# A hybrid decoder layer on eight cores: two delay queues in the attention, startup units by quarters with spare matmuls, and the last tile by banks

## The chip, the cores and the metric

The kernel runs on 8 cores of one Trainium2 chip, without any exchange between them. The metric is the device time in microseconds of the slowest core. Each of the four sequences of the batch is shared by two cores: the even core runs the program of half 0 (the first 1152 tokens), the odd core the program of half 1 (the last 896 tokens, which attend to all 2048). The two programs differ in their instructions and their spans, so the time is that of the slower half.

Names of engines: PE is TensorE, DVE VectorE, ACT ScalarE, POOL GpSimd, SP the sync engine that issues most plain DMAs.

## The reference, cut to what matters

```python
h = rms_norm(x, norm_pre_w, 1e-6)
q, k, v, z_a, u_glu, z_c, ga, gc = split(h @ w_in)        # 2048 -> 11264 columns
q, k = partial_rotary(q), partial_rotary(k)               # 8 heads, two softmax maps each, 64 wide
p = softmax(mask(q k^T / 8)); a = p[0] - lam * p[1]; o = a @ v
o = rms_norm(o, subln_w, 1e-5) * 0.8 * silu(z_a);         y_attn = o @ w_o_attn
u = u[:1024] * sigmoid(u[1024:])                          # GLU
u = layer_norm(causal_depthwise_conv(u, 31 taps))
u = silu(u) * silu(z_c);                                  y_conv = u @ w_pw2 + b
m = sigmoid(ga) * y_attn + sigmoid(gc) * y_conv
out = x + rms_norm(m @ w_out, norm_post_w, 1e-6)
```

## The kernel before, in words

The activations stay in SBUF with features on the partitions: `hTo` holds the core's own tokens, `hTx` (half 1 only) the other half's, both as bf16 copies of x times the norm's weight; the token's factor R is multiplied in later, at each eviction. The input projection's weights come in 44 panels of 256 columns, each as four DMAs of 128 by 1024 that POOL issues (L164, with a cast from f32 to bf16) into `wring`, a ring of four slots. `panel(k)` asks for the panels up to k+3; a load waits until PE has finished with the slot's old panel, and POOL takes its instructions strictly in the order in which the program wrote them.

The stages, in order of time:

- Startup. x comes in three groups of about 384 tokens (288 and 320 in half 1), each in four quarters. `own_half` casts a quarter (DVE for the even quarters, ACT for the odd), `own_sq` squares it on ACT, `own_sum` adds the squares on DVE, `own_sums` adds over partitions on PE and computes the reciprocal root on DVE, `own_factors` spreads it into R. `glu_mm(cc, g)` (L649) is one unit of 32 matmuls, of panel cc and group g, and `glu_ev` evicts it. SP issues the x loads, and its third group waits for half of panel 2.
- Convolution. Each finished GLU chunk goes out to DRAM (`usc`) and back in four shifted copies (`u4`); `conv` (L693) waits for them.
- Projections for z, q and k (L770, L816), then the first values.
- Attention. `att_stream` walks over the steps of all heads: scores of the step after next (`emit_qk`, L899), exp on ACT (L905), the mask on DVE (L910), then the step's product with V (`emit_pv`, L922). A finished query slot is copied out and `finalize` appends its DVE work (L949 to L961) to one queue `late`, from which `run_late` takes 6 (half 0) or 4 (half 1) operations at each step. After a head's last slot come the root of its norm (L506 to L516) and the scaling of `zoz` (L970). Between the steps lies fill work in four parts, one for each pair of heads: the next values (`v_unit`, L770) and the conv gate (`zc_pieces`, L1021: the eviction `zv` L1028 on DVE, tanh L1029 on ACT, two products L1030 and L1032 on DVE), and in the fourth part the transposes of finished heads (`oz_turns`, L999).
- Merge. Eight pairs of panels `ga`, `gc` (L1291) with `uT` (L1295) and `ozT` (L1301). The first two panels are loaded by `f_load(0)` and `f_load(1)`, the first slice of the output weights by `wop_load(0)`; all are DMAs of POOL, written after the attention. `f_begin` transposes the last two heads.
- Output. `g_mm` (L1343) makes four banks per tile of 128 tokens; `g_out` squares all four on ACT (L1355), takes the root, scales and adds x on DVE (L1364, L1367) and stores halves.

Every wait is set by a tracker (`Trk`) from the order of the program; the engines run their own instructions in order.

## Time and profile before

| | us |
|---|---|
| median of 3 runs | 1187.24 (1183.41 to 1218.34) |
| the profiled execution, device time | 1181.25 |
| its span on the slowest core (core 6, half 0) | 1179.7 |
| its span on the cores of half 0 | 1176.5 to 1179.7 |
| its span on the cores of half 1 | 1168.9 to 1171.2 |

The profiled execution is 1.55 us longer than its span, and the three runs lie 2.2 us and more above it. Rows of the trace are of core 6 for half 0 and of core 5 for half 1. The page puts PE at 93% busy, DVE at 47%, ACT at 27%, POOL at 9%.

### The profile page before, as it was taken

Reading aid. Unit: us, or ns where it says so; the run is one execution under the profiler, and the core shown is the slowest. Engines: PE = TensorE matmul, PEld = TensorE weight load, DVE = VectorE, ACT = ScalarE, POOL = GpSimd, SP = SyncE. Lnnn points to the kernel's source line nnn. Section 1 sums busy time; section 2 is a strip of 40 time slices with the busy share of each in tenths; the row PEclk is TensorE's granted clock in tenths of the full one; section 3 lists DMA queues with packets and bytes.
Section 4 is the critical chain, followed back from the end, with each engine's and each line's share of the span. In section 5 each row is a group of like instructions: output and inputs, shape, how many; then the busy total and the mean of one; then the engine's idle time right before and its main releaser. Section 6 shows DMA issues by size and latency. Waiting matters only on the chain.

```text
span 1179.7 us, 21808 instructions; the slowest of 8 cores (1168.9 to 1179.7 us)
## 1 busy us (share of the span) xinstructions
PE 1096.0 (93%) x8042; PEld 674.0 (57%) x8042; DVE 551.1 (47%) x1290; ACT 323.7 (27%) x500; POOL 102.1 (9%) x196
## 2 busy tenths in 40 slices
PE   2699999999999998899888999999999999999995
PEld 1355556886666774577444566666666666654442
DVE  5573444426556136766677633333333333315333
ACT  3442223432101165566444311111111111102111
POOL 1111010011101100000000001101101010000000
PEclk9899999999999998899899999999999999999998
DMA  8929767554665632322142305337266183064442
GB/s 251 220 46 174 143 114 150 106 86 81 139 135 113 139 57 57 57 49 51 37 73 37 55 18 108 55 53 114 46 128 110 34 144 57 16 179 161 158 160 95
DMA packets 49792, 118.11 MB, mean 100 GB/s; under 512 B 5520, under 2 KB 11920, under 8 KB 46352
## 3 DMA queue, kind: packets, MB, share of 16 engines
q0 software_dynamic: 27648, 62.93, 32.8%
q1 hardware_dynamic: 21744, 53.53, 14.9%
q8 instruction: 69, 1.13, 0.4%
...
q10 hardware_dynamic: 288, 0.18, 0.0%
...
## 4 chain that ended last, share of the span: by engine, by line
PE 81%; DVE 9%; issue 3%; DMA 3%; ACT 3%; DVEq 0%; SPq 0%; ACTq 0%
PE ps L1291 21%; PE ps L816 11%; PE ps L1343 11%; PE ps L770 10%; PE ps L649 9%; PE ps L1301 5%; PE ps L1295 5%; PE ps L693 3%; PE ps L1021 2%; PE ps L922 2%; DMA r<-usc 2%; PE ps L899 2%; DVE zoz L970 1%; DVE r L1028 1%; DVE r L958 1%
## 5 line engine op out<-in xcount | busy, mean ns | idle before, releaser
L1291 PE MATMUL ps<-hTo,wring 128*128 128x384 bf16 x1536 | 257.5, 326 | 0.0
L1291 PEld LDWEIGHTS ps<-hTo,wring 128*128 128x128 bf16 x1536 | 150.3, 98 | 99.2
L164 POOL DMA_DIRECT2D wring<-wp x176 | 93.4, 549 | 835.9 <-PE ps L1291 242.0
L649 PE MATMUL ps<-hTo,wring 128*128 128x384 bf16 x768 | 130.9, 332 | 9.9 <-ACT hTo L545 4.2
L770 PE MATMUL ps<-wring,hTo 128*128 128x256 bf16 x1152 | 135.6, 273 | 1.2 <-PE ps L899 1.2
L1308 ACT ACTIVATE zoz<-zoz 128x384 f32<-128x384 f32 x96 | 50.0, 522 | 315.3 <-DVE zoz L1306 315.3
L816 PE MATMUL ps<-hTo,wring 128*128 128x384 bf16 x768 | 125.0, 326 | 0.0
L770 PEld LDWEIGHTS ps<-wring,hTo 128*128 128x128 bf16 x1152 | 108.6, 98 | 21.2 <-issue 8.3
L1306 DVE TENSOR_TENSOR zoz<-ps,R 128x384 f32<-128x384 f32 x96 | 53.5, 558 | 128.0 <-PE ps L1291 127.8
L649 PEld LDWEIGHTS ps<-hTo,wring 128*128 128x128 bf16 x768 | 75.6, 100 | 63.1 <-issue 16.5
L905 ACT ACTIVATE r<-ps 128x1024 bf16<-128x1024 f32 (+2 forms) x104 | 92.8, 905 | 47.6 <-PE ps L899 44.2
L816 PEld LDWEIGHTS ps<-hTo,wring 128*128 128x128 bf16 x768 | 75.1, 98 | 49.9 <-issue 0.2
L1021 PE MATMUL ps<-hTo,wring 128*128 128x384 bf16 x384 | 81.2, 349 | 10.9 <-DVE r L1028 8.8
L1310 DVE TENSOR_TENSOR zoz<-ps,zoz 128x384 f32<-128x384 f32 x48 | 26.8, 558 | 104.7 <-PE ps L1301 103.2
L922 PE MATMUL ps<-r 128*128 128x129 bf16 x720 | 65.7, 229 | 8.0 <-ACT r L946 3.7
L922 PEld LDWEIGHTS ps<-r 128*128 128x128 bf16 x720 | 51.4, 102 | 23.5 <-issue 17.8
L1343 PE MATMUL ps<-wring,r 128*128 128x512 bf16 x288 | 63.5, 379 | 0.0
L1343 PE MATMUL ps<-r 128*128 128x512 bf16 x288 | 63.5, 379 | 0.0
L1021 PEld LDWEIGHTS ps<-hTo,wring 128*128 128x128 bf16 x384 | 34.2, 102 | 41.0 <-issue 25.7
L899 PE MATMUL ps<-r 64*128 64x256 bf16 (+1 forms) x464 | 40.0, 263 | 10.8 <-ACT r L905 10.8
L1343 PEld LDWEIGHTS ps<-wring,r 128*128 128x128 bf16 x288 | 28.2, 98 | 34.0
L1343 PEld LDWEIGHTS ps<-r 128*128 128x128 bf16 x288 | 28.2, 98 | 33.9
...
## 6 DMA issues: line engine op xcount, KB each, us to landing
...
hTo<-xr SPq DMA_DIRECT2D x9, 1024.0 KB, 6.8
...
r<-wop POOLq DMA_DIRECT2D x4, 1024.0 KB, 13.8
zoz<-wop POOLq DMA_DIRECT2D x4, 1024.0 KB, 14.9
r<-wout POOLq DMA_DIRECT2D x4, 1024.0 KB, 20.5
```

Source lines behind the costliest of these rows:

```text
L164: eng.dma_start(out=it[1][0], in_=it[1][1]).then_inc(self.dsem[it[2]], 16)
L649: t.op('pe', lambda e, dc=dc, x=x: e.matmul(bank(2 * par + x, n), lhsT=w[:, dc, 128 * x:128 * x + 128], rhs=hTo[:, dc, c:c + n], start=(dc ...
L770: t.op('pe', lambda e, dc=dc: e.matmul(bank(b, 256, 256 * x), lhsT=get(dc), rhs=w[:, dc, :], start=(dc == 0), stop=(dc == 15)), reads=[box ...
L816: t.op('pe', lambda e, dc=dc: e.matmul(bank(b, n), lhsT=w[:, dc, 128 * ci:128 * ci + 128], rhs=get(dc), start=(dc == 0), stop=(dc == 15)), ...
L899: t.op('pe', lambda e, kt=kt, qo=qo, qn=qn, o=o, c=c: e.matmul(bank(pb + c, qn, o), lhsT=KT[hp][64 * c:64 * c + 64, 128 * kt:128 * kt + 12 ...
L905: t.op('act', lambda e: e.activation(out=et[:, :, 0:w], in_=src, func=AF.Exp, scale=0.125), reads=[('ps', pb), ('ps', pb + 1)], writes=[(' ...
L922: t.op('pe', lambda e, kt=kt, sub=sub, o=o, c=c, begin=begin, final=final: e.matmul(bank(4 + sub, 129, 256 * c), lhsT=et[:, c, o:o + 128], ...
L1021: t.op('pe', lambda e, dc=dc: e.matmul(bank(b, n), lhsT=w[:, dc, 128 * (cc % 2):128 * (cc % 2) + 128], rhs=get(dc), start=(dc == 0), stop= ...
L1291: t.op('pe', lambda e, dc=dc, k=k, w=w, o=o, cs=cs, c0=c0, n=n: e.matmul(o[k], lhsT=w[:, dc, cs], rhs=hTo[:, dc, HALO + c0:HALO + c0 + n], ...
L1295: t.op('pe', lambda e, fc=fc, o=o, wsl=wsl, cs=cs, c0=c0, n=n: e.matmul(o[3], lhsT=wsl[:, 1, fc, cs], rhs=uT[:, fc, 32 + c0:32 + c0 + n], ...
L1301: t.op('pe', lambda e, fc=fc, o=o, wsl=wsl, cs=cs, c0=c0, n=n: e.matmul(o[2], lhsT=wsl[:, 0, fc, cs], rhs=ozT[:, fc, c0:c0 + n], start=(fc ...
L1343: t.op('pe', lambda e, dc=dc, wsrc=wsrc: e.matmul(bank(b), lhsT=mT[:, dc, i * 128:(i + 1) * 128], rhs=wsrc[:, dc, c0:c0 + 512], start=(dc ...
```

## The change

- Attention. The single queue becomes two, `urgent` (a slot's finish) and `lazy` (the norm's root, now for two heads at once, and the scaling of `zoz`). `pump` takes from them only as long as a running estimate of DVE's time stands no more than 1 us ahead of PE's. Masks are written at the start of the next step. There are four `osb` and six `accs` buffers. In the conv gate the product with `uT` moves to POOL (`zw`), tanh and the one remaining DVE product are written one and two steps later through `zlate`. The fill is laid out by a table for each half, and two panels change places for it.
- Startup. PE starts with matmuls on tiles that are already there and whose result nobody reads (`spare`), then takes the first units by quarters of the contraction. Casts of the next group are written ahead of the roots and factors, units use three pairs of banks, and SP loads the third group after half of panel 1, with panel 2 behind it.
- Merge. The first two units' gates come ahead of `f_begin`, which uses two banks.
- End. The last tile is squared, scaled and stored bank by bank, its stores on two queues.

The loads of the merge are written where they were, after the attention. The diff, cut to its core:

```diff
-    p += [rng(C_V), rng(C_V + 256), rng(C_ZC), rng(C_V + 512), rng(C_V + 768), rng(C_ZC + 256), rng(C_ZC + 512), rng(C_ZC + 768)]
+    p += [rng(C_V), rng(C_V + 256), rng(C_ZC), rng(C_V + 512), rng(C_ZC + 256), rng(C_V + 768), rng(C_ZC + 512), rng(C_ZC + 768)]
...
-P_V = (20, 21, 23, 24)
-P_ZC = (22, 25, 26, 27)
+P_V = (20, 21, 23, 25)
+P_ZC = (22, 24, 26, 27)
...
-            self.rate = 6
+            self.fill = ((('v', 1), ('z', 0, 1)), (('v', 2), ('z', 2)), (('z', 3), ('v', 3), ('z', 4)), (('z', 5, 6, 7),))
...
-            self.rate = 4
+            self.fill = ((('v', 1), ('z', 0)), (('z', 1), ('v', 2)), (('z', 2, 3), ('v', 3)), (('z', 4, 5, 6, 7),))
...
+    def glu_mm(cc, g, base=None, quart=False, mid=None, spare=None):
...
+        for k, (d0, x) in enumerate((d0, x) for d0 in range(0, 16, step) for x in (1, 0)):
...
+            if mid and k == (3 if quart else 0):
+                mid()
+            if spare and k in (1, 3, 5):
+                spare()
...
+    def run_masks():
+        while masks:
+            v, nm = masks.pop(0)
+            t.op('dve', lambda e, v=v: e.tensor_tensor(out=v, in0=v, in1=tri.unsqueeze(1).to_broadcast([128, 2, 128]), op=ALU.mult),
+                 reads=['cb', nm], writes=[nm])
...
+    def pump():
+
+        while now['dve'] <= now['pe'] + 1.0:
+            for q in (urgent, lazy):
+                if q and q[0][1] <= now['pe']:
+                    run_first(q)
+                    break
+            else:
+                return
...
+    def run_zlate(flush=False):
+
+        while zlate:
+            zlate.pop(0)()
+            if not flush:
+                return
...
+        if si == NS - 1 and h % 2:
+            hs = (h - 1, h)
+            for f in rsqrt_ops(rstdp[:, 9 * (h - 1):9 * (h - 1) + 18], ssqp[:, 9 * (h - 1):9 * (h - 1) + 18], 18, 1.0 / 128, 1e-5,
+                               [('ssqh', x, i) for x in hs for i in range(NT)], [('rstdh', x) for x in hs]):
+                late(lazy, h - 1, 0.27, f)
...
         for n in range(len(pairs)):
+            run_masks()
             if n + 2 < len(pairs):
                 emit_qk(n + 2)
-            run_late(H.rate)
+            run_zlate()
+            pump()
             yield 1.0
...
+                run_zlate(True)
                 t.op('dve', lambda e: e.tensor_tensor(out=zv, in0=bank(b, n), in1=rv, op=ALU.mult), reads=[('ps', b)] + rn, writes=[('zt', p)])
-                t.op('act', lambda e: e.activation(out=sv, in_=zv, func=AF.Tanh, scale=0.5), reads=[('zt', p)], writes=['zs'])
-                t.op('dve', lambda e: e.scalar_tensor_tensor(out=zv, in0=sv, scalar=1.0, in1=zv, op0=ALU.add, op1=ALU.mult),
-                     reads=[('zt', p), 'zs'], writes=[('zt', p)])
-                t.op('dve', lambda e: e.tensor_tensor(out=uv, in0=uv, in1=zv, op=ALU.mult),
-                     reads=[('zt', p), ('u2T', cc, g)], writes=[('u2T', cc, g)])
+                spent('dve', 0.6)
+                t.op('pool', lambda e: e.tensor_tensor(out=zw[p][:, 0:n], in0=uv, in1=zv, op=ALU.mult),
+                     reads=[('zt', p), ('u2T', cc, g)], writes=[('zw', p)])
+
+                def tanh():
+                    t.op('act', lambda e: e.activation(out=sv, in_=zv, func=AF.Tanh, scale=0.5), reads=[('zt', p)], writes=['zs'])
+
+                def prods():
+                    t.op('dve', lambda e: e.scalar_tensor_tensor(out=uv, in0=sv, scalar=1.0, in1=zw[p][:, 0:n], op0=ALU.add, op1=ALU.mult),
+                         reads=[('zw', p), 'zs'], writes=[('u2T', cc, g)])
+                    spent('dve', 0.6)
+                zlate.extend((tanh, prods))
...
-    load_upto(2)
+    load_upto(1)
...
-    wait_for('sp', [('W', 2, 1)])
+    wait_for('sp', [('W', 1, 1)])
     for i in range(4):
         x_load(8 + i)
+    wait_for('pool', [('xs', 1)])
+    load_upto(2)
...
+    def spare(k, q):
+
+        for x in range(k):
+            t.op('pe', lambda e: e.matmul(bank(5, 256), lhsT=hTo[:, 4 * q, 0:128], rhs=hTo[:, 4 * q, 0:256], start=True, stop=True),
+                 reads=[('hTo', 0, q)], writes=[('ps', 5)], sig=(x == k - 1))
+    spare(14, 1)
+    glu_mm(0, 0, 0, quart=True)
     own_sums(0)
-    glu_mm(0, 0)
-    own_factors(0)
-    own_run(4)
-    own_run(5)
-    glu_ev(0, 0)
-    own_run(6)
-    own_run(7)
+    spare(6, 3)
...
+    glu_mm(0, 1, 2, quart=True, spare=lambda: spare(3, 3))
+    own_factors(0)
+    glu_ev(0, 0)
+    own_sum(4)
+    own_sq(6)
+    own_sum(5)
+    own_sq(7)
+    glu_mm(1, 0, 0)
+    own_sum(6)
+    own_sum(7)
+    glu_mm(1, 1, 4, mid=lambda: own_sums(1))
+    glu_ev(1, 0)
+    own_half(8)
+    own_half(9)
+    own_roots(1)
+    own_half(10)
+    own_half(11)
+    glu_mm(0, 2, 0, quart=True, mid=lambda: own_factors(1))
     glu_ev(0, 1)
-    glu_mm(1, 1)
-    glu_ev(1, 0)
-    glu_mm(2, 0)
+    glu_mm(2, 0, 2)
...
+        for what in H.fill[g]:
+            if what[0] == 'v':
+                for u in units(0, NK):
+                    fill += v_unit(what[1], u, fb)
...
+                spent('pe', 0.8)
+                pump()
                 done += 1
...
-        tb = Banks([6, 7, 4, 5])
+        tb = Banks([2, 6])
...
+                if it == 0:
+                    merge_head(0, 0, 0, 0)
+                    merge_head(1, 0, 0, 1)
+                    f_begin()
+                elif it > 1:
+                    merge_head(it, pi, ci, tg)
+                merge_tail(it, pi, ci, tg)
...
+    def g_last(i):
+
+        par = i % 2
+        b0 = 4 * par
+        t.handover([('ost', par, hh) for hh in range(2)], [('ol', k) for k in range(4)])
+
+        def ov(k):
+            return ost[par][:, 512 * k:512 * k + 512]
+        for k in range(4):
+            g_mm(i, k)
+            g_square(i, b0 + k, k)
+            if k == 3:
+                t.op('dve', lambda e: e.tensor_reduce(out=ssq2[:, i:i + 1], in_=ssq4, axis=AX.X, op=ALU.add),
+                     reads=[('ssq4', x) for x in range(4)] + ['small'], writes=[('ssq2', i)])
+            t.op('dve', lambda e, k=k: e.tensor_tensor(out=ov(k), in0=bank(b0 + k), in1=wvs[:, 512 * k:512 * k + 512], op=ALU.mult),
+                 reads=[('ps', b0 + k), 'wvs', ('ssq4', k)], writes=[('ol', k)])
+        g_root(i, [])
+        for k in range(4):
+            t.op('dve', lambda e, k=k: e.scalar_tensor_tensor(
+                out=ov(k), in0=ov(k), scalar=rstd2[:, i:i + 1], in1=xr[par][:, 512 * k:512 * k + 512], op0=ALU.mult, op1=ALU.add),
+                reads=[('xr', par), ('ol', k), ('rstd2', i)], writes=[('ol', k)])
+            t.dma(('sp', 'act')[k % 2], io["out"][i * 128:(i + 1) * 128, 512 * k:512 * k + 512], ov(k), reads=[('ol', k)], key=('outl', k))
```

GpSimd in the program of half 1, from its first panel to the first slice of output weights (`wring<-wp` are panel loads, `hTx<-wop` is `wop_load`). Before:

```order
L164 DMA wring<-wp 128x1024 x120
L164 DMA hTx<-wop 128x4096
L164 DMA wring<-wp 128x1024 x8
L164 DMA hTx<-wop 128x4096
L164 DMA wring<-wp 128x1024 x8
```

And now:

```order
L164 DMA wring<-wp 128x1024 x104
L1099 TENSOR_TENSOR r<-uT,r 128x448 x4
L164 DMA wring<-wp 128x1024 x8
L1099 TENSOR_TENSOR r<-uT,r 128x448 x12
L164 DMA wring<-wp 128x1024 x8
L164 DMA hTx<-wop 128x4096
```

Of the 120 panel loads that stood in one run, the last 8 (`f_load(0)` and `f_load(1)`) and the first slice now stand behind the last twelve products `zw` of the conv gate (L1099).

TensorE at the start of half 0 (the 128x1 and 128x128 matmuls of `small` and `r` are the sums and the factors, those with `wring` the GLU units). Before:

```order
L595 MATMUL ps<-small,r 128x1 x3
L649 MATMUL ps<-hTo,wring 128x384 x32
L613 MATMUL ps<-r,small 128x128 x3
L649 MATMUL ps<-hTo,wring 128x384 x32
L595 MATMUL ps<-small,r 128x1 x3
L649 MATMUL ps<-hTo,wring 128x384 x32
```

And now:

```order
L1146 MATMUL ps<-hTo 128x256 x14
L663 MATMUL ps<-hTo,wring 128x384 x32
L602 MATMUL ps<-small,r 128x1 x3
L1146 MATMUL ps<-hTo 128x256 x6
L663 MATMUL ps<-hTo,wring 128x384 x8
L1146 MATMUL ps<-hTo 128x256 x3
L663 MATMUL ps<-hTo,wring 128x384 x8
L1146 MATMUL ps<-hTo 128x256 x3
L663 MATMUL ps<-hTo,wring 128x384 x8
L1146 MATMUL ps<-hTo 128x256 x3
L663 MATMUL ps<-hTo,wring 128x384 x8
L622 MATMUL ps<-r,small 128x128 x3
```

The first unit no longer stands behind the sums, the second unit comes by quarters with spare matmuls (L1146) between them, and the first factors follow it.

TensorE in half 1 from the last piece of the conv gate (L1021, now L1089) to the start of the merge (`hTo,wring` x32: the gates; `uT,hTx`: the product that reads the first slice of output weights). Before:

```order
L1021 MATMUL ps<-hTo,wring 128x448 x4
L922 MATMUL ps<-r 128x129 x8
L899 MATMUL ps<-r 128x256 x4
L999 MATMUL ps<-cbs,zoz 128x128 x2
L922 MATMUL ps<-r 128x129 x24
L1291 MATMUL ps<-hTo,wring 128x448 x32
L1295 MATMUL ps<-uT,hTx 128x448 x8
L999 MATMUL ps<-cbs,zoz 128x128 x14
```

And now:

```order
L1089 MATMUL ps<-hTo,wring 128x448 x4
L955 MATMUL ps<-r 128x129 x8
L924 MATMUL ps<-r 128x256 x4
L955 MATMUL ps<-r 128x129 x8
L924 MATMUL ps<-r 128x256 x4
L1067 MATMUL ps<-cbs,zoz 128x128 x5
L955 MATMUL ps<-r 128x129 x8
L924 MATMUL ps<-r 128x256 x4
L1067 MATMUL ps<-cbs,zoz 128x128 x2
L955 MATMUL ps<-r 128x129 x24
L1389 MATMUL ps<-hTo,wring 128x448 x32
L1393 MATMUL ps<-uT,hTx 128x448 x8
```

Two more steps of scores and values stand between the last gate piece and the merge. Behind what is shown, a second unit of gates now comes ahead of the transposes of the last heads.

## Rows read from the trace of the kernel before

**Rows 1.** Spans and granted TensorE clock of the cores.

```profile
core 5: 1171.2 us, clock 0.982
core 6: 1179.7 us, clock 0.977
```

**Rows 2.** Core 6's attention: stretch, length, busy (instructions) of PE, PEld, DVE, ACT, POOL, clock.

```profile
416.00:663.00 247.00, 215.97 (x2047) 140.63 (x2048) 163.47 (x630) 134.99 (x201) 17.40 (x33) 0.93 0.28 50
500.00:570.00 70.00, 67.52 (x730) 48.58 (x726) 47.18 (x208) 45.56 (x68) 4.23 (x8) 1.00 0.26 50
```

**Rows 3.** The same of core 5.

```profile
440.00:770.00 330.00, 310.40 (x3353) 210.08 (x3347) 160.75 (x562) 203.17 (x238) 17.98 (x34) 0.98 0.23 42
540.00:690.00 150.00, 147.25 (x1652) 105.24 (x1651) 69.61 (x260) 95.55 (x111) 5.81 (x11) 1.00 0.19 38
```

**Rows 4.** Timeline of core 6: a stall in the attention.

```profile
464.53 0.52 ACT L1029 ACTIVATE r<-r 128x384 f32<-128x384 f32 x1 [7.14 <-DVE r L1028]
...
465.47 0.61 PE L899 MATMUL ps<-r 64*128 64x128 bf16 x8 [4.17 <-ACT r L905]
```

**Rows 5.** Timeline of core 5: panel and x loads, first conv store, first conv.

```profile
32.77 6.34 POOL L164 DMA_DIRECT2D wring<-wp  x12 [13.28 <-DMA r<-xf]
...
48.76 1.95 SPq L164 DMA_DIRECT2D r<-xf  x4
...
84.77 0.33 SPq L164 DMA_DIRECT2D usc<-uT  x1
...
106.87 4.90 PE L693 MATMUL ps<-r 128*32 128x448 bf16 x64 [2.15 <-DMA r<-usc]
```

**Rows 6.** Timeline of core 6: the first conv.

```profile
111.08 4.10 PE L693 MATMUL ps<-r 128*32 128x384 bf16 x96 [1.91 <-DMA r<-usc]
```

**Rows 7.** Timeline of core 5, POOL: the load of the first output-weight slice.

```profile
691.14 0.53 POOL L164 DMA_DIRECT2D hTx<-wop  x1
```

**Rows 8.** Timeline of core 5: last gate piece to the first merge unit.

```profile
765.71 0.93 PE L1021 MATMUL ps<-hTo,wring 128*128 128x448 bf16 x4
...
766.75 0.62 DVE L1028 TENSOR_TENSOR r<-ps,R 128x448 f32<-128x448 f32 x1 [1.72 <-PE ps L1021]
...
769.98 6.21 PE L1291 MATMUL ps<-hTo,wring 128*128 128x448 bf16 x32
...
776.03 1.68 PE L1295 MATMUL ps<-uT,hTx 128*128 128x448 bf16 x8
...
777.54 1.43 PE L999 MATMUL ps<-cbs,zoz 128*128 128x128 bf16 x12
...
780.19 1.67 PE L1301 MATMUL ps<-hTx 128*128 128x448 bf16 x8 [0.69 <-ACT hTx L1004]
```

**Rows 9.** Timeline of core 5: the gate's last product, on DVE.

```profile
768.87 0.62 DVE L1032 TENSOR_TENSOR uT<-uT,r 128x448 bf16<-128x448 bf16 x1
```

**Rows 10.** Timeline of core 6, POOL: two panels and a slice issued together.

```profile
756.17 2.11 POOL L164 DMA_DIRECT2D wring<-wp  x4 [41.07 <-PE ps L1291]
...
761.37 0.53 POOL L164 DMA_DIRECT2D zoz<-wop  x1 [0.48 <-PE ps L1301]
```

**Rows 11.** DMA issues of core 6 (KB each, us to landing): slices at 761.37, 714.57.

```profile
zoz<-wop POOLq DMA_DIRECT2D x1, 1024.0 KB, 15.7
r<-wop POOLq DMA_DIRECT2D x1, 1024.0 KB, 13.7
```

**Rows 12.** Timeline of core 6: last gate piece to the first merge unit.

```profile
662.07 0.55 DVE L1028 TENSOR_TENSOR r<-ps,R 128x384 f32<-128x384 f32 x1
...
662.92 5.36 PE L1291 MATMUL ps<-hTo,wring 128*128 128x384 bf16 x32
...
668.12 1.46 PE L1295 MATMUL ps<-uT,r 128*128 128x384 bf16 x8
```

**Rows 13.** Timeline of core 5: the last tile's square and last addition.

```profile
1160.13 1.88 ACT L1355 ACTIVATE uT<-ps 128x2048 bf16<-128x2048 f32 x1 [11.46 <-PE ps L1343]
...
1166.84 1.23 DVE L1367 TENSOR_TENSOR hTo<-hTo 128x1024 f32<-128x1024 f32 x1
```

288 lines of the change are left out of this document (160 added, 128 removed).

## The prediction

> **What bounds the kernel now.** I read the spans of the cores first. Half 0 ends last, at 1179.7, and half 1 is 8.5 us behind it, at 1171.2 [rows 1]. The time is that of the slower half, so each part is worked out for both. PE is the engine that bounds: in undisturbed stretches it is idle for 2.75 of 150 us in half 1 [rows 3] and for 2.48 of 70 in half 0 [rows 2], at a granted clock of 1.00. So I looked for the places where it is worse than that, and there are four: the start, the attention, the step into the merge, and the last tile.
>
> **Start.** In half 1 the first convolution can't begin until the first GLU chunk has been out to DRAM and back: the store is issued at 84.77, PE starts on the copies at 106.87, having waited for them [rows 5]. Half 0 begins its convolution at 111.08 in the same way [rows 6]. So what counts is how much sooner the first GLU chunk is done, and that needs all three groups of x. SP issues the third at 48.76, after half of panel 2. It now goes after half of panel 1, four 128x1024 loads sooner. POOL issues from 32.77 on, and 16 us for some six loads makes 2.7 us a load: up to 10.7 us sooner. The other end is VectorE, whose casts, roots and factors for the third group still stand in one line; I bound that gain from below by 3. Half 1: **-8** (-3 to -11). Half 0, whose store hangs on three groups of 384 in the same line and whose conv begins 4.2 us later: -10 (-4 to -13). The spare matmuls run on data that is there before the first panel; where PE is idle anyway they cost nothing. If the panel were already there they would cost their own time: the 29 up to the end of the second unit are some 3.2 us, as 128x256 bf16 columns at the merge's rate (6.21 us for 32 of 448 [rows 8], 0.43 ns a column). That is inside the range.
>
> **Attention.** In half 0, from 416 to 663, PE is busy for 215.97 of 247 us at a clock of 0.93 [rows 2]. It idles for 31.0 us; at the undisturbed share (2.48/70 = 0.0354) it would idle for 8.7. Excess 22.3. The lost clock is 216 x 0.07 = 15.1. The most that can be had is 37. One stall shows what happens: the eviction `zv` and its tanh stand behind the queued norm work, ACT waits 7.14 us for DVE, and the scores wait 4.17 for the exp behind that tanh [rows 4]. The change takes on this order directly: tanh is written a step after `zv`, and queue work goes only when DVE has time by the estimate. I take -30 (-20 to -37). In half 1, from 440 to 770, PE idles for 19.6 of 330 us [rows 3]; at 0.0183 (2.75/150) it would be 6.0, so 13.6 in excess, and the clock at 0.98 costs 310 x 0.02 = 6.2. Together 20 at most; **-15** (-8 to -19).
>
> **Step into the merge.** This is where I expect the change to give time back. `zw` is a new product on POOL, and POOL takes its instructions in order. The eight loads of `f_load(0)` and `f_load(1)` and the slice of `wop_load(0)` are still written after the attention, thus now behind the last `zw`. Before, nothing of POOL's stood there: half 1 issued that slice at 691.14 [rows 7], 79 us before the first merge gates at 769.98 [rows 8]. Now:
>
> - The last gate piece ends on PE at T (before: 765.71 + 0.93 = 766.64), `zv` starts 0.1 later and takes 0.62 [rows 8], then `zw`. No row shows a product on POOL. From below its price is the same product on DVE, 0.62 [rows 9]; from above I allow four times that, 2.5. I take 1.2, nearer to the row. With hand-overs of 0.1 the loads start at t0 = T + 2.1.
> - The rows have the same burst once, two panels and a slice issued together: from 756.17 to the slice at 761.37 [rows 10], which lands 15.7 later [rows 11]: t0 + 20.9. With the 13.7 of the other slice [rows 11] it is t0 + 18.9.
> - The merge gates began 3.34 after T (769.98 - 766.64). Two steps and some transposes now stand between, 2.4 more: A = T + 5.8. So t0 = A - 3.7, and the slice is there at A + 17.2.
> - The first product that needs it came 6.05 after the gates' start (776.03 - 769.98 [rows 8]). PE therefore waits about 11.2 (9.1 by the other slice), for the panel first and then for the slice.
> - After such an idle stretch I add 2 (1 to 3) for a lower clock. Of the present 1.2 us of gap ahead of `ozT` at 780.19, behind transposes that start at 777.54 and take 1.43 [rows 8], the second unit's gates now fill what there is: -1.2.
>
> Half 1: **+12** (+8 to +15). In half 0 the gates follow the last piece directly (`zv` 662.07, gates 662.92, product 668.12 [rows 12]): t0 is about A, so the slice comes at A + 21 and PE waits 21 - 5.2 = 15.8; with +2 and -2.5, +15.3 (+12 to +19). What hides these loads otherwise is gone: the fill has ended, and everything PE still has is behind that slice.
>
> The Trainium skill would price the product itself: "GPSIMD Engine Reference" (section 3.1, Elementwise) gives some 2.6 cycles per element for two inputs on GpSimd, about 1.96 times VectorE's time. By that page of the Trainium skill an estimate for 448 columns is 1.0 to 1.2 us, no other sum than mine; no run here shows it.
>
> **End.** PE's last work is followed by an 8 us chain: one square over 2048 columns from 1160.13 (1.88 us), root, scalings, the last addition from 1166.84 (1.23 us) [rows 13]. By banks, three of the four squares and the first scalings go under the matmuls of later banks, and the last pass is 512 columns instead of 1024 ahead of its store: 1.88 x 3/4 = 1.4 saved on the square, about 0.6 on the last addition, and some 1.4 of the scaling pass now ahead of the root. Both halves: **-3.4** (-2.5 to -4.5). The two store queues cost nothing that hangs on anything later.
>
> **Sums.** Half 1: 1171.2 - 8 - 15 + 12 - 3.4 = 1156.8. Half 0: 1179.7 - 10 - 30 + 15.3 - 3.4 = 1151.6. Half 1 now ends last. The profiled execution was 1.55 longer than its span, which makes 1158.4, and the median of the runs shown stood some us above it (1187.24 against 1181.25, the fastest 1183.41, 2.2 above). I forecast **1159**, 2.4% below 1187.24. Two per cent, 1163.5, is about what a measurement of this kernel can tell from no change.
>
> **The rivals.**
>
> *The loads don't hold up the merge.* Then half 1 loses the +12 (it keeps -1.2): 1171.2 - 8 - 15 - 1.2 - 3.4 = 1143.6, 1145 to 1146 as a time. For it: POOL's own span is only 9%, and the DMA queues are at 0.2 to 0.3 busy [rows 2, 3], so a burst alone could land faster than in rows 11. Against: 13.7 is the least that a slice took, the issue itself is 5.2, and even 10 less would leave half the order effect. Chance 0.15.
>
> *The attention's gain does not come in half 1.* The waits there are spread thinly (13.6 of 330), DVE's 160.75 busy us are not fewer by much, and the clock may stay at 0.98. With -4 in place of -15 it is 1167.8 and 1169 to 1170. For it: the estimate that steers `pump` doesn't know of ACT, which is busy for 203 of 330 [rows 3]. Against: half of the excess has the shape of rows 4. Chance 0.21.
>
> *Half 0 becomes the bound.* DVE is busy for 163.47 of 247 us there [rows 2], and in the stretches with gate units more; if `zw` on POOL and DVE get in each other's way, the gain is 20 and not 30: 1161.6 and 1163. Chance 0.06. The Trainium skill has a rule for this, in "SBUF — State Buffer" (section Who interferes with whom): a VectorE instruction with two SBUF inputs and a GpSimd instruction that reads SBUF take turns, and the second waits for the whole of the first. No run of before shows it, since POOL had no such instruction.
>
> *Slower: the product on POOL is the bound of each unit.* `prods` is written two steps behind `zv`, some 3.5 us, and stands in DVE's order ahead of later masks and hand-overs of slots; each of the 24 units of half 0 (16 in half 1) then waits for D - 3.5 where D is the product's time. It decides from D of about 5, eight times the DVE row: 24 x 1.5 = 36 in half 0 eats the whole gain of its attention, and 1179.7 - 10 + 6 + 15.3 + 4 (the later loads) - 3.4 is 1191.6 and 1194. For it: no row bounds POOL from above. Against: eight times is far from the nearest row. Chance 0.04.
>
> **How the numbers follow.** The forecast has 0.54. Its own range comes from the ends of its terms: with startup and attention at their small ends and the merge at +15, half 1 is at 1172.7; with all at their best, at 1145; taken together, not all at an end, 1150 to 1168. The range reaches from 1143 (the first rival) to 1176 (the second, with a startup of -3). Below 1163.5 lie some three quarters of the forecast case, the first rival and part of the third: 0.40 + 0.15 + 0.02 = 0.57. Slower 0.04, within 2% the rest, 0.39.
>
> **What the next profile would show.** If I am right: PE waits some 11 us at the first merge unit of half 1 and 15 in half 0, first for `wring` and then for the slice, both put down to DMA; GpSimd rows of `zw` of about 1.2 us, with the loads directly behind the last one; the first conv at about 99 in half 1 and 101 in half 0; no wait of ACT of several us for `zv`; the last store some 10 us behind the last matmul; half 1 ends last. If the loads are issued before the last `zw`, or land within 10 us, I am wrong by the third term; if the idle share of the attention in half 1 stays above 0.04, by the second; if the first conv stays behind 104, by the first.

## The result, and the profile after

The median is 1174.01 us after and 1184.32 before, on the same chip; the ratio is 0.9903, with a 95% interval of 0.9883 to 0.9922. The ratio is taken over the executions in which no part of the chip ran slowed (four of five on either side). The change made the kernel 1.0% faster, not 2.4%. As forecast, half 1 now ends last. This is the view of the cores, the one that answers to [rows 1]:

```profile
core 5: 1171.5 us, clock 0.982
core 6: 1160.1 us, clock 0.984
```

To compare the terms of the sum I cut each core's span at three marks: the first matmul of the scores, the first of the merge's gates, the first of the output. The table has the median of the four cores of a half, before and after, and the forecast term.

| stage | half 1 | change | forecast | half 0 | change | forecast |
|---|---|---|---|---|---|---|
| start, up to the attention | 439.5, 441.9 | +2.4 | -8 | 414.1, 412.4 | -1.7 | -10 |
| attention | 329.3, 314.9 | -14.4 | -15 | 247.1, 221.1 | -26.0 | -30 |
| merge | 293.2, 306.4 | +13.2 | +12 | 378.7, 391.9 | +13.2 | +15.3 |
| last matmul to the end | 11.5, 7.8 | -3.7 | -3.4 | 14.2, 11.5 | -2.7 | -3.4 |
| span | 1170.5, 1167.0 | -3.5 | -14.4 | 1178.6, 1161.2 | -17.4 | -28.1 |

Three of the four terms came as worked out. The start did not, in either half. Two more marks, the first convolution and the first z unit (the projection for z behind the GLU units), split it, again as medians of four cores:

| part of the start | half 1 | change | half 0 | change |
|---|---|---|---|---|
| up to the first convolution | 107.1, 104.9 | -2.2 | 109.8, 102.8 | -7.0 |
| from there to the first z unit | 68.7, 74.1 | +5.4 | 83.0, 87.3 | +4.3 |
| from there to the attention | 263.8, 263.0 | -0.8 | 221.3, 222.4 | +1.1 |

**Attention.** The windows over the attention of core 5 and of core 6, with the columns of [rows 2]:

```profile
445.20:758.90 313.70, 303.74 (x3356) 207.81 (x3356) 147.13 (x488) 203.55 (x238) 27.68 (x37) 1.00 0.14 30
```

```profile
411.70:632.80 221.10, 203.27 (x2055) 135.22 (x2054) 151.79 (x554) 138.73 (x202) 32.90 (x44) 1.00 0.18 38
```

PE idles for 10.0 us in half 1 and 17.8 in half 0, where it idled for 19.6 and 31.0 in the windows of [rows 2, 3], and the granted clock is 1.00 in both, where it was 0.98 and 0.93. PE's busy time, for the same matmuls, is 6.7 and 12.7 us shorter; the prediction had put 6.2 and 15.1 down to the clock.

**Merge.** The timeline of GpSimd on core 5 at the end of the attention, and behind it that of PE at the first merge unit, the answer to [rows 8]:

```profile
753.26 1.04 POOL L1099 TENSOR_TENSOR r<-uT,r 128x448 f32<-128x448 bf16 x1 [8.22 <-DVE r L1097]
754.25 0.60 POOL L164 DMA_DIRECT2D wring<-wp  x1
757.06 3.77 POOL L164 DMA_DIRECT2D wring<-wp  x7 [2.22 <-issue]
760.80 0.56 POOL L164 DMA_DIRECT2D hTx<-wop  x1
```

```profile
758.87 0.92 PE L1389 MATMUL ps<-hTo,wring 128*128 128x448 bf16 x4 [0.52 <-DMA wring<-wp]
761.85 0.92 PE L1389 MATMUL ps<-hTo,wring 128*128 128x448 bf16 x4 [2.07 <-DMA wring<-wp]
...
775.74 3.15 PE L1393 MATMUL ps<-uT,hTx 128*128 128x448 bf16 x8 [3.96 <-DMA hTx<-wop]
```

And the first gates of half 0, on core 6:

```profile
632.84 1.44 PE L1389 MATMUL ps<-hTo,wring 128*128 128x384 bf16 x4 [3.58 <-DMA wring<-wp]
```

The loads stand directly behind the last `zw`. The gates trickle, four matmuls at a time, each behind a load of its panel, and the product that reads the slice starts 16.87 us after the gates (775.74 - 758.87); without the wait it was 6.05 [rows 8]. I had said 17.2. Its eight matmuls then take 3.15 us instead of 1.68; the granted clock is 0.83 from 770 to 800 us. PE's wait ahead of the very first gates (0.52 us, and 3.58 in half 0) lies before the mark, so the table counts it as attention. The instructions of the `zw` line, min, median and max in ns:

```profile
L1099 POOL TENSOR_TENSOR r<-uT,r x16: 1037/1040/1163, 515.6 to 753.3; 128x448 f32<-128x448 bf16 x16
```

**Start.** SP, VectorE and PE on core 5 after the change; these answer to [rows 5]:

```profile
40.30 2.28 SPq L164 DMA_DIRECT2D r<-xf  x4
...
86.67 0.33 SPq L164 DMA_DIRECT2D usc<-uT  x1
```

```profile
54.10 1.48 DVE L548 TENSOR_TENSOR hTo<-r,cfs 128x1280 bf16<-128x1280 f32 x1
...
66.10 0.82 DVE L556 TENSOR_TENSOR r<-r 128x640 f32<-128x640 f32 x1
...
75.22 0.49 DVE L561 TENSOR_TENSOR r<-r 128x320 f32<-128x320 f32 x1
...
84.78 0.49 DVE L679 TENSOR_TENSOR r<-ps,R 128x320 f32<-128x320 f32 x1 [3.53 <-ACT R L624]
```

```profile
106.14 5.68 PE L713 MATMUL ps<-r 128*32 128x448 bf16 x64 [5.74 <-DMA r<-usc]
...
181.50 12.96 PE L790 MATMUL ps<-wring,hTo 128*128 128x256 bf16 x96 [4.39 <-DVE r L683]
```

And VectorE on core 5 before the change, the group's first cast and the last step of its sums:

```profile
63.58 1.48 DVE L541 TENSOR_TENSOR hTo<-r,cfs 128x1280 bf16<-128x1280 f32 x1
...
74.71 0.49 DVE L554 TENSOR_TENSOR r<-r 128x320 f32<-128x320 f32 x1
```

The third group of x is issued 8.5 us sooner (40.30, it was 48.76), and its first cast runs 9.5 us sooner, at 54.10. But its squares are summed from 66.10 to 75.7 only, where the sums ended at 75.2 before. Evictions, roots and factors come behind that, and the first chunk is stored at 86.67, 1.9 us *later* than before. (On the four cores of half 1 the store is at 85.1 to 87.3, it was 84.0 to 86.1; in half 0 it is at 84.7 to 86.2, it was 87.1 to 88.3.) The first convolution starts 0.7 us sooner on this core and now waits for its copies for 5.74 us. And there is a wait that was not there before: PE stands for 4.39 us ahead of the first z unit (L790), for an eviction of the last GLU unit (L683). It is 4.2 to 4.4 us on all eight cores, most of the +5.4 and nearly all of the +4.3 in the table above.

**End.** The last tile on core 5, the answer to [rows 13]:

```profile
1164.17 0.60 ACT L1463 ACTIVATE uT<-ps 128x512 bf16<-128x512 f32 x1 [2.77 <-PE ps L1454]
...
1166.17 2.74 DVE L1508 SCALAR_TENSOR_TENSOR hTo<-hTo,small 128x512 f32<-128x512 f32 x4
```

One square of 512 columns is left behind the last matmul.

### The profile page after: what moved, and what is told of

The parts are those of the page before. It is cut to its first block, busy times and chain, and to the rows that moved or that the text cites. A ratio compares the mean times of both kernels' runs of the same rounds, so it can differ in the third digit from the quotient of the medians.

```text
span 1171.5 us, 22570 instructions; the slowest of 8 cores (1160.1 to 1171.5 us)
## 1 busy us (share of the span) xinstructions
PE 1094.4 (93%) x8355; PEld 666.0 (57%) x8355; DVE 520.5 (44%) x1180; ACT 397.5 (34%) x567; POOL 119.0 (10%) x212
## 4 chain that ended last, share of the span: by engine, by line
PE 83%; DMA 7%; DVE 4%; issue 3%; ACT 2%; SPq 1%; POOL 0%; DVEq 0%; ACTq 0%; POOLq 0%
PE ps L1389 16%; PE ps L836 14%; PE ps L790 13%; PE ps L1454 8%; PE ps L955 7%; PE ps L924 5%; PE ps L663 4%; PE ps L1404 4%; PE ps L1393 4%; PE ps L1089 4%; DMA r<-usc 3%; PE ps L713 2%; DMA hTx<-wop 1%; DMA zoz<-xf 1%; SPq L164 1%
## 5 line engine op out<-in xcount | busy, mean ns | idle before, releaser
L931 ACT ACTIVATE r<-ps 128x1024 bf16<-128x1024 f32 (+2 forms) x192 | 185.8, 980 | 110.1 <-PE ps L924 107.8
L1389 PE MATMUL ps<-hTo,wring 128*128 128x448 bf16 x1024 | 202.2, 355 | 4.7 <-DMA wring<-wp 4.7
L1389 PEld LDWEIGHTS ps<-hTo,wring 128*128 128x128 bf16 x1024 | 100.1, 98 | 101.8 <-issue 10.6
L955 PE MATMUL ps<-r 128*128 128x129 bf16 x1456 | 118.2, 220 | 5.8 <-DVE r L1004 1.3
L663 PE MATMUL ps<-hTo,wring 128*128 128x320 bf16 (+1 forms) x768 | 107.7, 300 | 8.4 <-ACT hTo L552 2.5
L790 PE MATMUL ps<-wring,hTo 128*128 128x256 bf16 x896 | 108.2, 277 | 4.7 <-DVE r L683 4.4
L790 PEld LDWEIGHTS ps<-wring,hTo 128*128 128x128 bf16 x896 | 85.2, 99 | 24.2 <-issue 13.7
L836 PE MATMUL ps<-hTo,wring 128*128 128x448 bf16 x512 | 98.9, 354 | 0.0
L663 PEld LDWEIGHTS ps<-hTo,wring 128*128 128x128 bf16 x768 | 75.1, 100 | 39.8 <-issue 13.6
L836 PEld LDWEIGHTS ps<-hTo,wring 128*128 128x128 bf16 x512 | 50.3, 98 | 47.3 <-issue 1.7
L790 PE MATMUL ps<-wring,hTx 128*128 128x256 bf16 x576 | 72.3, 273 | 0.8 <-PE ps L924 0.8
L836 PE MATMUL ps<-hTx,wring 128*128 128x384 bf16 x384 | 63.5, 326 | 0.0
L790 PEld LDWEIGHTS ps<-wring,hTx 128*128 128x128 bf16 x576 | 52.2, 98 | 15.7 <-issue 9.9
L1089 PE MATMUL ps<-hTo,wring 128*128 128x448 bf16 x256 | 59.3, 354 | 1.9 <-PE ps L924 1.1
L1393 PE MATMUL ps<-uT,hTx 128*128 128x448 bf16 x256 | 55.1, 359 | 4.0 <-DMA hTx<-wop 4.0
L1404 PE MATMUL ps<-hTx 128*128 128x448 bf16 x256 | 55.2, 361 | 1.2 <-ACT hTx L1072 1.2
## 6 DMA issues: line engine op xcount, KB each, us to landing
hTx<-wop POOLq DMA_DIRECT2D x8, 1024.0 KB, 14.2
```

The costliest lines, as they stand in the source:

```text
L663: t.op('pe', lambda e, dc=dc, x=x: e.matmul(bank(base + x, n), lhsT=w[:, dc, 128 * x:128 * x + 128], rhs=hTo[:, dc, c:c + n], start=(dc == ...
L790: t.op('pe', lambda e, dc=dc: e.matmul(bank(b, 256, 256 * x), lhsT=get(dc), rhs=w[:, dc, :], start=(dc == 0), stop=(dc == 15)), reads=[box ...
L836: t.op('pe', lambda e, dc=dc: e.matmul(bank(b, n), lhsT=w[:, dc, 128 * ci:128 * ci + 128], rhs=get(dc), start=(dc == 0), stop=(dc == 15)), ...
L931: t.op('act', lambda e: e.activation(out=et[:, :, 0:w], in_=src, func=AF.Exp, scale=0.125), reads=[('ps', pb), ('ps', pb + 1)], writes=[(' ...
L955: t.op('pe', lambda e, kt=kt, sub=sub, o=o, c=c, begin=begin, final=final: e.matmul(bank(4 + sub, 129, 256 * c), lhsT=et[:, c, o:o + 128], ...
L1089: t.op('pe', lambda e, dc=dc: e.matmul(bank(b, n), lhsT=w[:, dc, 128 * (cc % 2):128 * (cc % 2) + 128], rhs=get(dc), start=(dc == 0), stop= ...
```

## The experiments

Each was timed against the kernel before; the ratio stands with its interval. Marks are medians of the four cores of a half, half 1 first. "Both edits" is the kernel e5_both; which of the others start from it is said with each.

The marks come from one profiled execution of each kernel, and programs with the same start show how they scatter. Up to the attention half 1 has the same program in e2_banks, e5_both, e10_pump and e12_tanh: its first convolution comes at 101.6 to 104.7 there, its attention at 430.6 to 432.4. Half 0 has the same in these and e6_conv, and begins its attention at 406.5 to 410.4. So a difference of some 2 us at half 1's attention, and of 3 to 4 us at the other two marks, is not clear of the scatter.

| kernel | ratio to before | first conv | attention begins | attention | merge |
|---|---|---|---|---|---|
| before | 1 | 107.1, 109.8 | 439.5, 414.1 | 329.3, 247.1 | 293.2, 378.7 |
| changed | 0.9903 (0.9883 to 0.9922) | 104.9, 102.8 | 441.9, 412.4 | 314.9, 221.1 | 306.4, 391.9 |
| e1_early | 0.9808 (0.9785 to 0.9830) | 103.9, 101.3 | 441.9, 411.0 | 313.1, 218.5 | 295.2, 378.7 |
| e2_banks | 0.9850 (0.9822 to 0.9877) | 104.7, 102.3 | 432.2, 406.5 | 314.2, 221.2 | 307.8, 392.1 |
| e3_zwdve | 0.9816 (0.9785 to 0.9848) | 105.7, 101.5 | 444.3, 410.6 | 314.2, 219.0 | 293.6, 378.6 |
| e4_oldstart | 0.9906 (0.9888 to 0.9923) | 106.0, 111.8 | 439.4, 417.0 | 314.2, 221.7 | 310.0, 392.1 |
| e5_both | 0.9718 (0.9684 to 0.9752) | 104.3, 103.1 | 432.4, 407.4 | 313.1, 218.4 | 293.6, 377.9 |
| e6_conv | 0.9666 (0.9646 to 0.9687) | 104.7, 102.7 | 430.1, 410.2 | 313.2, 218.4 | 295.3, 377.8 |
| e7_third | 0.9750 (0.9733 to 0.9768) | 111.4, 109.1 | 438.4, 413.5 | 313.1, 218.4 | 293.6, 377.8 |
| e8_fac | 0.9701 (0.9677 to 0.9724) | 100.8, 102.1 | 429.6, 406.1 | 313.1, 219.2 | 294.5, 377.9 |
| e9_oldthird | 0.9780 (0.9738 to 0.9821) | 107.5, 111.1 | 437.5, 415.8 | 313.2, 219.1 | 293.6, 377.9 |
| e10_pump | 0.9920 (0.9894 to 0.9945) | 101.6, 105.5 | 430.9, 410.4 | 337.8, 245.3 | 293.6, 378.6 |
| e11_best | 0.9676 (0.9643 to 0.9709) | 103.8, 100.5 | 426.8, 405.6 | 313.1, 218.5 | 293.6, 377.8 |
| e12_tanh | 0.9813 (0.9775 to 0.9850) | 103.8, 104.2 | 430.6, 408.4 | 326.2, 233.4 | 293.6, 379.4 |
| e13_nospare | 0.9734 (0.9681 to 0.9788) | 104.9, 103.3 | 435.6, 408.2 | 312.9, 219.1 | 293.6, 377.9 |

### The merge: e1_early and e3_zwdve

```diff
         if g == 3:
             t.handover(oth_res + lnbuf + ...)
+            f_load(0)
+            f_load(1)
+            wop_load(0)
...
-    f_load(0)
-    f_load(1)
-    wop_load(0)
```

> The changed kernel with f_load(0), f_load(1) and wop_load(0) written at the start of the fourth part of the attention, ahead of its zw products. Theory (the loads stand behind the last zw on GpSimd): the wait for panel and slice at the first merge unit goes, and with it the low clock behind it; merge start to first output matmul falls from 308 to about 295 us in half 1 and from 392 to about 379 in half 0; spans about 13 us shorter, 1155 to 1158 in half 1, time about 1160. Rival (the longer merge comes from its new order, gates of two units ahead of the transposes, or from the clock): 308 and 392 stay, time about 1173.

```diff
-                t.op('pool', lambda e: e.tensor_tensor(out=zw[p][:, 0:n], in0=uv, in1=zv, op=ALU.mult),
+                t.op('dve', lambda e: e.tensor_tensor(out=zw[p][:, 0:n], in0=uv, in1=zv, op=ALU.mult),
```

> The changed kernel with the product zw on VectorE instead of GpSimd, all else the same. Theory (the order on GpSimd costs the merge its early loads): merge start to first output matmul falls to about 295 in half 1 and 379 in half 0, as with the earlier loads. The attention then carries 16 products of 0.62 (10 us) in half 1 and 24 of 0.55 (13 us) in half 0 on VectorE: if the two queues have room for them it stays at 314 and 221 us, time about 1160; rival, the attention's gain came from taking this product off VectorE: it goes back toward 325 and 240, time about 1170.

Both give the merge its old length, to 295.2 and 293.6 in half 1 and to 379 in half 0, and both are about 1% faster than the changed kernel, with spans near 1155 in half 1. GpSimd and PE of the first of them, on core 5:

```profile
682.70 0.55 POOL L164 DMA_DIRECT2D hTx<-wop  x1
```

```profile
756.15 6.21 PE L1389 MATMUL ps<-hTo,wring 128*128 128x448 bf16 x32
762.20 1.68 PE L1393 MATMUL ps<-uT,hTx 128*128 128x448 bf16 x8
```

The slice is issued 73 us ahead of the gates, and neither they nor the product wait. So the lost 13 us are the order on GpSimd, not the new order of the merge. And the product itself is worth next to nothing there: with it on VectorE the attention is 1.1 us longer in half 1 and 0.5 in half 0 than in e1_early. The rival, that the attention's gain came from taking it off VectorE, falls.

Why it is worth so little shows on VectorE. On core 5 of the changed kernel, one `zw` and an instruction of VectorE that starts during it, a step of a slot's finish with two inputs in SBUF:

```profile
725.51 1.04 POOL L1099 TENSOR_TENSOR r<-uT,r 128x448 f32<-128x448 bf16 x1 [8.44 <-DVE r L1024]
```

```profile
725.63 1.07 DVE L1021 SCALAR_TENSOR_TENSOR r<-r,small 128x128 f32<-128x128 f32 x1
```

Its 56 instructions on that core, min, median and max in ns, in the changed kernel and, behind it, in e3_zwdve:

```profile
L1021 DVE SCALAR_TENSOR_TENSOR r<-r,small x56: 341/352/1069, 452.2 to 761.3; 128x128 f32<-128x128 f32 x56
```

```profile
L1021 DVE SCALAR_TENSOR_TENSOR r<-r,small x56: 344/352/354, 444.1 to 754.5; 128x128 f32<-128x128 f32 x56
```

The instruction takes 1.07 us instead of 0.35 and ends 0.15 us behind `zw`; where GpSimd has no product, none of the 56 takes longer than 0.354. So VectorE waits for the product that it was to be spared. In e1_early, with the product on GpSimd, VectorE is busy in the attention for 146.8 us on core 5 and 149.9 on core 6; in e3_zwdve, which does 16 products of 0.625 us and 24 of 0.558 more on it, for 151.1 and 149.0. The move frees 4.3 of 10.0 us in half 1 and none of 13.4 in half 0.

### The banks: e2_banks

```diff
-    zb = Banks([0, 1, 2, 3])
+    zb = Banks([2, 3, 0, 1])
```

> The changed kernel with the first z units taking the bank pairs in the order 2, 3, 0, 1. Theory (with three pairs of banks at the start, the last GLU unit sits in banks 0 and 1, which the first z unit takes, and PE waits for its eviction): the wait of 4.4 us ahead of the first z unit goes in all cores, attention begins 4 us earlier (about 438 in half 1, 408 in half 0), time about 1170. Rival (the wait only moves to the next eviction or to the copies of the convolution): attention begins within 1.5 us of 442 and 412, time 1173.

The theory holds, and its price was too low: attention begins 9.7 us earlier in half 1 and 5.9 in half 0. (e1_early and e5_both differ by the same exchange alone: 9.5 and 3.6.) The waits of PE between 170 and 260 us on core 5 of the changed kernel (us in total, times, longest):

```profile
PE ps L790 <- DVE r L683: 4.4, 1, 4.4
PE ps L740 <- ACT r L808: 3.3, 2, 2.1
PE ps L713 <- DMA r<-usc: 1.8, 1, 1.8
```

The kernel before, on core 5, where L720 is what L740 is now, the convolution's statistics:

```profile
PE ps L720 <- ACT r L788: 3.3, 2, 2.1
```

And the timeline of PE on core 7 with the banks exchanged:

```profile
176.20 10.65 PE L790 MATMUL ps<-wring,hTo 128*128 128x256 bf16 x96
...
237.91 3.17 PE L740 MATMUL ps<-r,small 128*128 128x448 f32 x8
240.91 19.27 PE L836 MATMUL ps<-hTo,wring 128*128 128x448 bf16 x101
```

The second wait went too. The statistics use banks from 2 upward; in the old order the last z units sat in 2 and 3, so the statistics waited for their evictions in half 1, before the change as well (3.3 us on core 5). Now those units sit in 0 and 1. The two waits are 7.4 to 7.7 us of the 9.7. The rest fits the clock: from 180 to 260 us the granted clock is 0.92 to 0.96 on the four cores of half 1 in the changed kernel and 0.98 to 1.00 with the banks exchanged, and 0.04 of 80 us would be some 3 us, an estimate. That the waits lowered it is not shown by itself.

### The start: e4_oldstart, e7_third, e9_oldthird, e8_fac, e13_nospare

e4_oldstart puts the startup of before into the changed kernel, in whole; its first lines:

```diff
-    load_upto(1)
+    load_upto(2)
...
-    spare(14, 1)
-    glu_mm(0, 0, 0, quart=True)
     own_sums(0)
-    spare(6, 3)
+    own_roots(0)
+    glu_mm(0, 0)
+    own_factors(0)
```

> The changed kernel with the startup of before (no spare matmuls, no quarters, the third group of x behind half of panel 2, two pairs of banks). Theory (in half 1 the new start gained nothing, because VectorE's line of sums, roots and evictions sets the first chunk's store, and lost 4.4 us by the banks): attention begins at about 439.5 in half 1 instead of 442.4, and at about 414.4 in half 0 instead of 412.7; half 1 sets the time, about 1170.5. Rival (the new start does give half 1 its 8 us, and something else lost more): attention begins at 447 or later in half 1, time 1178 or more.

Half 1 begins its attention at 439.4: for the half that sets the time, the old start is as good as the new one as it stands, 0.9906 against 0.9903. Half 0 is 4.6 us worse off without it, 2.6 us later than I expected.

e5_both has the edits of e1_early and e2_banks together, in short:

```diff
+            wop_load(0)
...
+    zb = Banks([2, 3, 0, 1])
```

> The changed kernel with both edits, the merge's loads ahead of the fourth part's zw products and the z units' banks in the order 2, 3, 0, 1. Theory (two separate losses, one behind the other on PE): they add; half 1 ends near 1146 (1154 less the 7 to 8 of the banks), half 0 near 1137, time about 1150. Rival (they overlap, since a core that comes earlier waits longer for its loads): no better than the earlier loads alone, 1159.

They add. With neither loss, half 1 begins its attention 7.1 us before the old kernel (439.5 to 432.4): 3 of them up to the first z unit, 4 behind it. The 4 are not the new start's own, since the exchanged banks also take away the statistics' wait that the kernel before had.

e7_third starts from this and takes back the early load alone:

```diff
-    load_upto(1)
+    load_upto(2)
     for i in range(4):
         own_run(i)
-    wait_for('sp', [('W', 1, 1)])
+    wait_for('sp', [('W', 2, 1)])
     for i in range(4):
         x_load(8 + i)
-    wait_for('pool', [('xs', 1)])
-    load_upto(2)
```

> As the kernel with both edits, but SP loads the third group of x after half of panel 2 and POOL asks for panel 2 at once, as before the change. Theory (VectorE's line of roots, evictions and sums sets the first chunk's store): in half 1 the first store and the first convolution come within 1.5 us of those with the earlier load, though the load is issued 8.5 us later; time unchanged within 2. The step of my prediction that failed says the other: the first convolution of half 1 comes 8 us later, time about 1157.

My theory at that point was wrong. In half 1 the first convolution comes 7.1 us later, as the step of the prediction says, and the attention 6.0. VectorE on core 5 shows where:

```profile
59.87 1.49 DVE L548 TENSOR_TENSOR hTo<-r,cfs 128x1280 bf16<-128x1280 f32 x1 [4.12 <-DMA r<-xf]
...
70.59 0.49 DVE L679 TENSOR_TENSOR r<-ps,R 128x320 f32<-128x320 f32 x1 [3.74 <-ACT R L624]
```

The new order writes the casts of the third group ahead of the second group's roots, so a late x holds up roots, factors and evictions. e9_oldthird is the counterpart: the old order with the early load (on e4_oldstart, with the merge's loads early):

```diff
-    load_upto(2)
+    load_upto(1)
...
-    wait_for('sp', [('W', 2, 1)])
+    wait_for('sp', [('W', 1, 1)])
     for i in range(4):
         x_load(8 + i)
+    wait_for('pool', [('xs', 1)])
+    load_upto(2)
```

> The startup of before in the changed kernel (with the merge's loads early), but SP loads the third group of x after half of panel 1, panel 2 behind it. Theory (where casts stand behind evictions, an earlier x lies waiting): the third group is issued some 8 us earlier than with the old start alone, yet half 1's first convolution stays within 2 us of 106 and attention within 2 of 439.4. The step of my prediction says 3 to 11 us earlier: convolution at 98 to 103, attention at 429 to 436.

Here the theory holds. SP issues the group at 39.7 to 45.0 on the four cores, and the first convolution is at 107.5 where the old order with the late load had 106.0; attention begins at 437.5, where the gap of 1.9 to 439.4 is less than the cores differ. So the early load is worth 6 to 7 us under the new order, which needs it, and nothing that shows under the old, which leaves the x lying until VectorE has done three evictions (its cast stands at 63.58 on core 5 of the kernel before). With the late load, the new order in itself (e7_third, 111.4) puts half 1's first convolution 5.4 us behind that of the old (e4_oldstart, 106.0), nearly what the load brings. In half 0 it does not: 109.1 against 111.8.

e8_fac shortens VectorE's line, from both edits:

```diff
-    glu_mm(0, 1, 2, quart=True, spare=lambda: spare(3, 3))
-    own_factors(0)
+    glu_mm(0, 1, 2, quart=True, mid=lambda: own_factors(0), spare=lambda: spare(3, 3))
```

> As the kernel with both edits, but PE spreads the first factors half way through the second unit (after two of its quarters) and not behind it. VectorE now sits idle for 6.1 us at 37.6 to 43.7 in half 1, waiting for them. Theory (VectorE's line sets the first store): its evictions, sums and roots move up by about 3 us, the first store goes at about 83.5 instead of 86.7, the first convolution waits 3 us less, attention begins about 3 us earlier, time about 1147. Rival (the DRAM round trip or PE's own order is the bound): store or convolution within 1 us of the kernel with both edits.

First convolution 3.5 us earlier, attention 2.8: the marks are as expected, but the step behind them is not. VectorE's first eviction, which was to move up by about 3 us, starts at 40.7 to 42.7 on the four cores of half 1, against 42.3 to 43.7 with both edits and 41.3 to 44.3 in e10_pump and e12_tanh, which have the same start; its wait for R on core 5 falls from 5.28 to 4.63 us only. Stores go at 82.3 to 85.7 (84.0 to 86.6 with both edits, 83.0 to 87.1 in those two). e10_pump has its first convolution at 101.6 without this edit. So the gain is not shown. In time the two can't be told apart either (0.9701 and 0.9718).

e13_nospare leaves out the spare matmuls, from both edits:

```diff
-        for x in range(k):
+        for x in range(0):
             t.op('pe', lambda e: e.matmul(bank(5, 256), ...
```

> As the kernel with both edits, without the spare matmuls. Theory (they fill idle time and only raise the clock of the first units, and half 1's startup hangs on VectorE and the DRAM round trip, not on PE): first convolution and attention of half 1 within 1.5 us of 104.3 and 432.4; half 0, whose PE has no wait for the copies, 1 to 3 us later. Rival (they cost their own 3 us, as I bounded them): both halves up to 3 us earlier.

Inconclusive: half 1's convolution is within 0.6, its attention 3.2 later, with one core at 429.4 and one at 441.8; the ratio's interval covers that of both edits. That they cost their own 3 us is not borne out, and that they gain anything is not shown.

### The first convolution's wait: e6_conv and e11_best

```diff
-        if n % 3 == 2:
+        if (n % 3 == 0 and n > 0) if NX else n % 3 == 2:
             next_conv()
...
-        if n in (3, 8, 13):
+        if n in ((0, 4, 8, 13) if NX else (3, 8, 13)):
```

> As the kernel with both edits, and in half 1 each of the first five convolutions one GLU unit later (the others before z units 0, 4, 8, 13). Theory (half 1's startup is held by the way of the first chunk to DRAM and back, not by PE's work or the x loads): the first convolution's wait of 4 to 6 us goes under one more unit of 6.4 us, attention begins about 4 us earlier in half 1, time about 1146. Rival (the copies of the next chunk are asked for behind each convolution, so the wait comes back at the later ones): attention begins within 1.5 us of the kernel with both edits.

On three of four cores the first convolution no longer waits, and PE's waits for copies between 95 and 262 us fall from 4.9 to 9.8 us to 2.7 to 4.6. Attention begins 2.3 us earlier in half 1, between the two expectations, but the scatter is of that size: half 0, which the edit leaves alone, begins its own 2.8 later. e11_best has this and the edit of e8_fac.

> Both edits, the first factors half way through the second unit, and half 1's convolutions one unit later. Theory (the first convolution's wait is one thing that either edit shortens): they add only in part; half 1's attention begins at 428 to 429 (432.4 with both edits, 429.6 and 430.1 with one more), half 0's at 406, time 1143 to 1146. Rival (they add in full): 427, with the time then set by half 0, no better than 1143.

Half 1 begins at 426.8, as if both gains added in full, and some 4 us before any of the four kernels with the start of both edits. How much of it is the one edit's and how much the other's, the marks don't show. It runs at 1146.37 us, ratio 0.9676, with all spans of the profiled execution between 1136 and 1143; e6_conv has 0.9666 and can't be told from it, and the interval of e11_best meets that of both edits. By these ratios both are some 3% faster than the kernel before and some 2% faster than the changed one.

### The attention: e10_pump and e12_tanh

```diff
-        while now['dve'] <= now['pe'] + 1.0:
+        while now['dve'] <= now['pe'] + 1.0e6:
```

> As the kernel with both edits, but the queues are emptied whenever an entry is ready, without the limit of 1 us ahead of PE. Theory (the attention's gain came from keeping queue work out of the way of evictions and masks): attention lengthens from 313 to 318 or more in half 1 and from 218 to 228 or more in half 0; time 1157. Rival (the gain is from the new fill table, the later tanh and the masks): within 2 us of 313 and 218.

```diff
                 zlate.extend((tanh, prods))
+                run_zlate(True)
```

> As the kernel with both edits, but tanh and the last product are written directly behind zv and zw, not one and two steps later. Theory (scores wait for an exp that stands on ScalarE behind a tanh that waits for zv): the waits of PE for exp come back, attention lengthens by 1 us or less for each of the 16 or 24 pieces: half 1 to 318 to 325, half 0 to 230 to 240; time 1158 to 1162. Rival (once the queue work is held back, zv is prompt and tanh costs nothing): within 2 us of 313 and 218.

Without the limit the attention lengthens by 24.7 and 26.9 us, about as long as before, or longer, and the time is 1173 and not 1157; with tanh and the last product directly behind, by 13.1 and 15.0, which is 1.2 us beyond the range given for half 1. The longest waits of PE in the attention of core 5, first without the limit, then with the tanh at once, then with both edits alone:

```profile
PE ps L955 <- DVE r L1004: 19.0, 4, 6.4
```

```profile
PE ps L955 <- DVE r L1004: 8.5, 5, 3.3
```

```profile
PE ps L955 <- DVE r L1004: 1.3, 2, 0.7
```

And core 6 without the limit, where L942 is the mask:

```profile
PE ps L955 <- DVE r L942: 14.2, 6, 6.1
```

L1004 is the copy of a finished query slot out of its banks, on VectorE. PE waits to reuse them. The granted clock falls too, from 1.00 with both edits to 0.96 and 0.98 on core 5, 0.94 and 0.97 on core 6. So the mechanism is the one I named, work in VectorE's line ahead of what PE waits for, but the thing waited for is the slot's copy in half 1 and, without the limit, the mask in half 0. The waits for exp, which e12_tanh was to bring back, do not come back: 1.3 us on core 5 and 3.2 on core 6 in all. The kernel before differs between its halves in the same way. First core 5, where L948 is the slot's copy and L905 exp, then core 6, where L1028 is the eviction `zv`:

```profile
PE ps L922 <- DVE r L948: 6.1, 7, 2.3
PE ps L899 <- ACT r L905: 1.5, 2, 0.8
```

```profile
PE ps L899 <- ACT r L905: 10.8, 6, 4.5
PE ps L1021 <- DVE r L1028: 8.8, 8, 2.2
```

Either run alone takes back more than half of the gain, so the limit and the later tanh are both needed. What the new fill table, the later masks and the further buffers add was not tried.

## Why the prediction was wrong

- **Start: the step that failed.** "So what counts is how much sooner the first GLU chunk is done ... up to 10.7 us sooner", and with it -8 for half 1. It measured +2.4. Two things stood in its place. First, in half 1 the earlier load did not make the first chunk earlier: the load came 8.5 us sooner, the store 1.9 later on core 5, and the first convolution 2.2 sooner in the median, at 104.9, behind the 104 that was the prediction's own sign of this error. The new order takes x sooner as well and puts it ahead of roots and evictions; the squares and sums of the group end at 75.7, as they did before the change (75.2). I had named VectorE's line as the other end of the range and not followed it operation by operation. e7_third and e9_oldthird show that load and order must be taken together. In half 0 this step was nearly right: its first convolution came 7.0 us sooner, at 102.8 for the 101 forecast. Second, a term was missing, in both halves. The units with banks given by hand are no longer counted in the alternation, so the last GLU unit changed from banks 2 and 3 to 0 and 1, where the first z unit begins: 4.2 to 4.4 us of waiting on every core. e2_banks takes it away, but its 9.7 us in half 1 are more than the missing term, as they hold the statistics' wait too (3.3 us), which stood in the kernel before. Of the 10.4 us by which half 1's term was off, 5.8 lie ahead of the first convolution and 5.4 between it and the first z unit; 0.8 came back behind that.
- **Attention: right.** -14.4 for -15, -26.0 for -30; with PE's first wait for a panel out of it, as in e1_early, -16.2 and -28.6. The excess of idle time over an undisturbed stretch, plus the lost clock, was a good measure of what can be had. One reason given against the second rival was wrong, that half of half 1's excess has the shape of [rows 4]: before the change PE waited there 1.5 us for exp, and 6.1 for the slot's copy.
- **Merge: right, in mechanism and size.** +13.2 for +12 and +15.3. The slice was there 0.3 us from the forecast, which is in part luck: the loads began 4.6 us ahead of the gates (3.7 in the working), took 6.6 us to the slice's issue (5.2) and 14.9 from there to the product (15.7), and these errors cancel. The 2 us for a lower clock, for which the working names no row, find one now: the slice's eight matmuls took 1.5 us longer, in a stretch at 0.83. e1_early takes the loss away.
- **The product on GpSimd: right.** 1.04 us, for 1.2. The estimate from the Trainium skill, "GPSIMD Engine Reference" (section 3.1, Elementwise), was 1.0 to 1.2, and the trace agrees. The rule of the Trainium skill, "SBUF — State Buffer" (section Who interferes with whom), shows too, on VectorE's side: its instruction with two SBUF inputs, started during a product, took 1.07 us instead of 0.35. On GpSimd's side the longest of the sixteen took 1.163 us against 1.040. So the engines did get in each other's way, as the third rival has it, and the move freed VectorE of no time in half 0. Half 0 still did not become the bound, since its attention's gain did not hang on the move (e3_zwdve).
- **End: right.** -3.7 for -3.4 in half 1, -2.7 in half 0.
- **The rivals.** Loads that don't hold the merge up, an attention gain that doesn't come, half 0 as the bound, a slow product: none happened. The whole range held the time, by the width that the second rival gave it, and that is luck, as the second rival's reason had no part in it; the forecast's own range, 1150 to 1168, did not hold it. The sign was right, the size less than half.
